# Value projection of layer 1 moved ahead of query and key

### What is the reference?

```python
def _qkv(x, w, b):
    q, k, v = jnp.split(x @ w + b, 3, axis=-1)
...
mod = jax.nn.silu(cond) @ w_ada + b_ada      # shift, scale, gate for mixer and experts
hp = _modulate(yp, sm_p, cm_p)               # x * (1 + scale) + shift
qp, kp, vp = _qkv(hp, na_w_qkv[j], na_b_qkv[j])
op = _merge_heads(_context_attention(qp, kp, vp)) @ na_w_out[j] + na_b_out[j]
...
yp = _layer_norm(DEEPNORM_ALPHA * yp + gm_p * op, ln_g[i, 0], ln_b[i, 0])
```

### What does the change do?

The two value weight blocks (`qkv_4`, `qkv_5`) are requested ahead of the others, and the value groups are numbered and computed ahead of the query groups. Value groups wait only for the token tile they read. VectorE modulates tile 2 after the affine step of tile 0, and evicts the six value groups ahead of the query groups and the dot rows. The bias row `bv` is loaded when the experts of layer 0 have ended, with a semaphore of its own. The transposes of the context keys wait for the key evictions.

```diff
--- before.py
+++ after.py
@@ -42,8 +42,8 @@
 DOT_ROWS = [4 * len(pieces) for pieces in DOTS]
 LOAD_ORDER = ["cond0", "cond1", "cond2", "cond3", "in_0", "sb0", "dot0_4", "in_1", "dot0_5", "dot0_6", "in_2", "dot0_7", "in_3", "dot0_8",
               "in_4", "dot0_9", "cond4", "in_5", "dot0_10", "cond5", "cond6", "out0", "moe0", "cond7", "cond8",
-              "sb1", "qkv_0", "dot1_4", "dot1_5", "qkv_1", "dot1_6", "dot1_7", "qkv_2", "dot1_8", "dot1_9", "qkv_3", "dot1_10", "dot1_11",
-              "qkv_4", "qkv_5", "out1", "moe1"]
+              "qkv_4", "qkv_5", "sb1", "qkv_0", "dot1_4", "dot1_5", "qkv_1", "dot1_6", "dot1_7", "qkv_2", "dot1_8", "dot1_9", "qkv_3",
+              "dot1_10", "dot1_11", "out1", "moe1"]
 LAST_DOTS = [f"dot{l}_{DOTS[l][-1]}" for l in range(DEPTH)]
 PIECES = {"out0": OUT_W, "out1": OUT_W, "moe0": MOE_W, "moe1": MOE_W}
 W_AT, W_SLOT, W_COUNT, W_PREV = {}, [], [], []
@@ -94,7 +94,7 @@
                   ("cond4", 1), ("in_5", 4), ("cond4_sum", 1), ("cond5", 1),
                   ("ut", 6), ("cond5_sum", 1), ("cond6", 1), *[(f"dft{n}", 2) for n in range(6)], ("cond6_sum", 1),
                   ("inv", 8), ("gm0", 4), *ending(0),
-                  ("cond7", 1), ("cond8", 1), ("cond7_sum", 1), ("cond8_sum", 1), ("xm1_0", 2), ("xm1_1", 2), ("xm1_2", 2), ("qk", 16), ("v", 6), ("kctx", 2), ("gm1a", 2), ("gm1b", 2), *ending(1)]:
+                  ("cond7", 1), ("cond8", 1), ("cond7_sum", 1), ("cond8_sum", 1), ("xm1_0", 2), ("xm1_1", 2), ("xm1_2", 2), ("v", 6), ("qk", 16), ("kctx", 2), ("gm1a", 2), ("gm1b", 2), *ending(1)]:
     G_AT[_name] = _at
     _at += _n
 
@@ -364,8 +364,8 @@
         expert_done = [sem(f"expert_done{l}") for l in range(DEPTH)]
         group_ready = sem("group_ready")
         evacuated = [sem(f"evacuated{b}") for b in range(8)]
-        first_in, x_in, filt_in, rows_in, rows_moe_in, moe_in, att_in, dft_in = (
-            sem(n) for n in ("first_in", "x_in", "filt_in", "rows_in", "rows_moe_in", "moe_in", "att_in", "dft_in"))
+        first_in, x_in, filt_in, rows_in, rows_moe_in, moe_in, att_in, bv_in, dft_in = (
+            sem(n) for n in ("first_in", "x_in", "filt_in", "rows_in", "rows_moe_in", "moe_in", "att_in", "bv_in", "dft_in"))
         scond_ready, mod_ready, scond_zero = sem("scond_ready"), sem("mod_ready"), sem("scond_zero")
         cond_sum_ready = sem("cond_sum_ready")
         sb_ready, dot_done = sem("sb_ready"), sem("dot_done")
@@ -594,7 +594,7 @@
                 load(W_AT["out0"] + s, A["hy_w_out"][0][:, s * 512:(s + 1) * 512], 8)
             experts(0)
             for name in LOAD_ORDER[LOAD_ORDER.index("cond7"):LOAD_ORDER.index("out1")]:
-                if name == "qkv_1":
+                if name == "dot1_4":
                     rows_after_experts(0)
                 load_named(name)
             for s in range(OUT_W):
@@ -723,11 +723,12 @@
             load_beta(0)
             moe_side(0)
 
+            pool.wait_ge(acc_ready, 1)
+            row_to_all(bv[:], A["na_b_qkv"][:, 2 * D:3 * D], D).then_inc(bv_in, 16)
             pool.wait_ge(ln_done, TT * 2)
             pool.dma_start(kctxT[:], A["cache_kT"].rearrange("(k p) t -> p k t", p=128)).then_inc(att_in, 16)
             pool.dma_start(vctx[:].rearrange("t (h d) -> t h d", d=DH),
                            A["cache_v"][0, 0].rearrange("h t d -> t h d")).then_inc(att_in, 16)
-            row_to_all(bv[:], A["na_b_qkv"][:, 2 * D:3 * D], D).then_inc(att_in, 16)
             pool.wait_ge(rows_landed, 1)
             nc.gpsimd.memset(bm[:, :, :, SAMPLE:], 0.0).then_inc(pad_ready, 1)
 
@@ -1139,9 +1140,17 @@
             turn_tile("xm1_1", x_block, 1)
             pe.wait_ge(norm_done, 2 * TT + 6)
             turn_tile("xm1_2", x_block, 2)
-            for t in range(TT):
-                for h in range(2):
-                    wait_evacuated(pe, G_AT[f"xm1_{t}"] + h)
+            for h in range(2):
+                i = W_AT[f"qkv_{4 + h}"]
+                wait_weights(pe, i)
+                w = w_view(i, 8, 512)
+                for t in range(TT):
+                    for half in range(2):
+                        wait_evacuated(pe, G_AT[f"xm1_{t}"] + half)
+                    out = bank(G_AT["v"] + TT * h + t)
+                    for k in range(KT):
+                        last = mm(out[:, :], hT[:, k, t * 128:(t + 1) * 128], w[:, k, :], k == 0, k == KT - 1)
+                    last.then_inc(group_ready, 1)
             for s in range(4):
                 i = W_AT[f"qkv_{s}"]
                 wait_weights(pe, i)
@@ -1152,25 +1161,16 @@
                         last = mm(out[:, 0:TOK], w[:, k, f * 128:(f + 1) * 128], hT[:, k, :], k == 0, k == KT - 1)
                     last.then_inc(group_ready, 1)
             for h in range(2):
-                i = W_AT[f"qkv_{4 + h}"]
-                wait_weights(pe, i)
-                w = w_view(i, 8, 512)
-                for t in range(TT):
-                    out = bank(G_AT["v"] + TT * h + t)
-                    for k in range(KT):
-                        last = mm(out[:, :], hT[:, k, t * 128:(t + 1) * 128], w[:, k, :], k == 0, k == KT - 1)
-                    last.then_inc(group_ready, 1)
-
-            for h in range(2):
                 out = bank(G_AT["kctx"] + h)
                 for j in range(4):
+                    wait_evacuated(pe, G_AT["qk"] + KT + 4 * h + j)
                     last = nc.tensor.transpose(out[:, j * 128:(j + 1) * 128], kT[:, 4 * h + j, 0:128], ident[:])
                 last.then_inc(group_ready, 1)
             pe.wait_ge(mod_ready, 5)
             gates("gm1a", 1, 16, (0,))
             gates("gm1b", 1, 16, (1,))
             wait_all_evacuated(pe, G_AT["out1_00"])
-            pe.wait_ge(att_in, 48)
+            pe.wait_ge(att_in, 32)
 
             units = TT * PAIRS
 
@@ -1970,12 +1970,20 @@
             modulate_lower("xm1_0", 1, 0, 8, 0)
             modulate_lower("xm1_0", 1, 0, 8, 0, 1)
             modulate_lower("xm1_1", 1, 0, 8, 1)
-            modulate_lower("xm1_2", 1, 0, 8, 2)
             dve.wait_ge(rows_moe_in, 32)
             for t in range(TT):
+                if t == 1:
+                    modulate_lower("xm1_2", 1, 0, 8, 2)
                 wait_group(dve, G_AT[f"xm1_{t}"] + 1)
                 affine_g(t, rows_moe)
                 affine_b(t, rows_moe[:, 2, :])
+            dve.wait_ge(bv_in, 16)
+            for n in range(6):
+                g = G_AT["v"] + n
+                h, t = divmod(n, TT)
+                hs = slice(h * 512, (h + 1) * 512)
+                wait_group(dve, g)
+                v.tensor_tensor(tok[:, t, hs], ps[bank_of(g)][:, :], bv[:, hs], ALU.add).then_inc(evacuated[g % 8], 1)
 
             for j in range(KT):
                 g = G_AT["qk"] + j
@@ -1988,13 +1996,6 @@
                 dot_row(1, r)
             cond_done(1, 16, 48, None)
             v.memset(credit[:, 4:5], 0.0).then_inc(mod_ready, 1)
-            dve.wait_ge(att_in, 48)
-            for n in range(6):
-                g = G_AT["v"] + n
-                h, t = divmod(n, TT)
-                hs = slice(h * 512, (h + 1) * 512)
-                wait_group(dve, g)
-                v.tensor_tensor(tok[:, t, hs], ps[bank_of(g)][:, :], bv[:, hs], ALU.add).then_inc(evacuated[g % 8], 1)
             for c, name in enumerate(("gm1a", "gm1b")):
                 for h in range(2):
                     g = G_AT[name] + h
```

### What did one profiled run look like?

How to read it: one execution, slowest core, us unless ns; L and a number is a source line. 1 busy time by engine, 2 the same in 40 slices (tenths; PEclk the granted TensorE clock), 3 DMA queues, 4 the chain that set the end, 5 groups by cost and what they waited for, 6 DMA issues and landing times.

```text
span 1089.6 us, 25741 instructions
## 1 busy us (share of the span) xinstructions
PE 1019.7 (94%) x10516; PEld 612.0 (56%) x10516; DVE 594.8 (55%) x1393; ACT 207.3 (19%) x497; POOL 318.6 (29%) x427
## 2 busy tenths in 40 slices
PE   8999999999899999999989999899979999999773
PEld 2545556565556666666555554575455666666442
DVE  6447897774743333333479991685574333333226
ACT  3142233002310000000240100562331000000002
POOL 1200000510145555555210000354014555555332
PEclk9999999999899999999989999699999999999997
DMA  9963467371999999999996886432096996999991
GB/s 331 402 240 116 176 251 289 127 273 75 350 397 406 406 405 406 357 406 406 369 367 255 327 302 235 149 103 69 10 364 257 407 406 263 383 402 405 406 356 58
DMA packets 101832, 319.00 MB, mean 293 GB/s; under 512 B 8417, under 2 KB 12705, under 8 KB 101377
## 3 DMA queue, kind: packets, MB, share of 16 engines
q1 hardware_dynamic: 91858, 299.65, 71.8%
q0 software_dynamic: 5776, 17.30, 4.7%
q10 hardware_dynamic: 4128, 1.05, 0.4%
HBM read 312.22 MB, written 5.77 MB: 292 GB/s over the span
## 4 chain that ended last, share of the span: by engine, by line
PE 78%; DVE 8%; DMA 6%; SPq 2%; POOL 2%; issue 2%; ACT 2%; DVEq 0%; ACTq 0%; POOLq 0%
PE bank L764 75%; DMA ring<-in_moe_w_down 4%; SPq L497 2%; POOL P L738 1%; PE bank L1203 1%; DVE st L1957 1%; DVE P L2017 1%; DVE hT L1735 1%; DMA group_row<-token_rows,rows_now 1%; DMA row_beta<-in_ln_b 1%; ACT x L1363 1%; PE bank L959 0%; DVE x L1761 0%; DVE x L2062 0%; PE bank L823 0%
## 5 line engine op out<-in xcount | busy, mean ns | idle before, releaser
L764 PE MATMUL bank<-ring,xgT 128*32 128x256 f32 x4224 | 243.0, 381 | 7.6 <-DMA ring<-in_moe_w_up 5.4
L764 PE MATMUL bank<-hT,ring 128*128 128x384 f32 x640 | 208.9, 489 | 2.1 <-DVE hT L1735 2.1
L764 PEld LDWEIGHTS bank<-ring,xgT 128*32 128x32 f32 x4224 | 146.2, 110 | 86.5 <-issue 8.6
L1922 DVE TENSOR_TENSOR he<-sa,bank 128x128 f32<-128x128 f32 x66 | 19.0, 288 | 297.6 <-ACT sa L1409 297.6
L764 PEld LDWEIGHTS bank<-hT,ring 128*128 128x128 f32 x640 | 122.2, 191 | 88.3 <-issue 5.3
L1559 DVE CUSTOM_DVE_ANT_0 ring<-ring,ring 128x1024 f32<-128x1024 f32 x120 | 146.8, 1224 | 4.6 <-PE bank L764 1.0
L764 PE MATMUL bank<-ring,heT 128*32 128x256 f32 x2112 | 129.0, 385 | 8.7 <-DMA ring<-in_moe_w_down 8.7
L764 PE MATMUL bank<-yg,ohT 32*128 32x256 f32 x1632 | 107.3, 391 | 3.4 <-DVE yg L1951 2.9
L764 PEld LDWEIGHTS bank<-ring,heT 128*32 128x32 f32 x2112 | 63.3, 110 | 64.4 <-issue 31.4
L718 POOL TENSOR_TENSOR yg<-ysb,gate_s 128x256 f32<-128x256 f32 x128 | 90.8, 731 | 19.5 <-ACT ysb L1414 12.0
L764 PEld LDWEIGHTS bank<-yg,ohT 32*128 32x128 f32 x1632 | 74.5, 184 | 36.4 <-issue 26.3
(11 more groups left out here) (279 smaller groups left out, 1108.0 us busy)
## 6 DMA issues: line engine op xcount, KB each, us to landing
ring<-in_moe_w_up SPq DMA_DIRECT2D x64, 2048.0 KB, 21.6
ring<-in_moe_w_down SPq DMA_DIRECT2D x32, 2048.0 KB, 18.5
ring<-in_k_ada SPq DMA_DIRECT2D x15, 2048.0 KB, 7.9
ring<-in_w_ada SPq DMA_DIRECT2D x9, 2048.0 KB, 14.6
ring<-in_na_w_qkv SPq DMA_DIRECT2D x6, 2048.0 KB, 11.7
ring<-in_hy_w_in SPq DMA_DIRECT2D x5, 2048.0 KB, 12.6
ring<-in_hy_w_out SPq DMA_DIRECT2D x2, 2048.0 KB, 13.6
ring<-in_na_w_out SPq DMA_DIRECT2D x2, 2048.0 KB, 9.6
```

Source lines behind the costliest of these rows:

```text
L764: return nc.tensor.matmul(out, lhsT, rhs, start=first, stop=last)
L1922: v.tensor_tensor(he[:], sa[:], ps[0][:, 128:256], ALU.mult).then_inc(S["he_ready"], 1)
```

### How fast was the old version?

| what | before |
|---|---|
| median of 3 runs | 1092.55 us (1089.73 to 1093.05) |
| the profiled execution | 1091.67 us, span 1089.6 us |
| PE busy | 1019.7 us (94%) |
| DVE busy | 594.8 us (55%) |
| ACT busy | 207.3 us (19%) |
| POOL busy | 318.6 us (29%) |
| chain that ended last | PE 78%, DVE 8%, DMA 6% |
| HBM traffic | 292 GB/s over the span |

### Faster or slower?

New time over old: 1.0055, so slower.

The changed kernel takes 1098.11 us (1097.79 to 1099.31 over 5 runs) against 1092.55 us (1089.73 to 1093.45, 5 runs): 1.0055 of the time before, 95% interval 1.004 to 1.007. On a second occasion, beside other runs, it measured 1096.78 us, ratio 1.0053 (1.003 to 1.0075). The profiled execution took 1098.11 us, its span is 1096.0 us.

The account below looks back on a forecast made before the run. TensorE was taken to bound layer 1 between experts and attention; now value ends 595.4, query group adds 5.1, VectorE's 86.4 us stream ends 687.0, gates 4.7: scores at 691.7, 6.4 us later. Forecast 1099.0 us, range 1095.5 to 1102.0.

Parts of the forecast that it names:

- The mechanism: Layer 1 projections: VectorE's stream can't start until the value groups are over, so TensorE waits for the last dot row.
- The first projection starts 2.1 us earlier: Layer 1, behind the experts: TensorE no longer waits for tile 2's modulation before its first projection, starting 2.1 us earlier.
- The VectorE stream keeps its length of 86.4 us and begins with the first query group: qT evictions and dot rows: starting after value (595.4) and the first query group (5.1 us), they end at 687.0.
- the 1.9 us of slow first passes: Start of the value stage: the first 38 TensorE passes take some 1.9 us more, added to 41.4 us of value.
- TensorE waits about 8 us ahead of the gates: Behind the key transposes: TensorE is done near 679 and waits 8 us for the last dot row at 687.0.
- Gates and copies take 4.7 us, perhaps a little more for the clock: Between dot rows and first scores: 4.7 us, giving 691.7 instead of 685.29, perhaps a little more for a lower clock.
- Everything behind shifts: From the first scores on: everything moves 6.4 us later, and nothing there looks able to give it back.
- The loads should keep up: Loads in the new order: they should keep up; no size given.

### Why was the prediction right?

The forecast was 1099.0 us, slower; the change measured 1098.11 us, 5.6 us above the kernel before. The mechanism was right and decided the outcome; two terms of the sum were off by 1.8 us each, and that they cancelled is luck.

**Main cause.** The dot rows, VectorE's products that make the gates, stand behind the query evictions in its program. With the value groups in front, that stream of 86.4 us begins 33 us later and ends after TensorE has finished the keys. TensorE then waits 8.17 us for it. With 8 of the 32 rows moved into the value stage, where VectorE was idle, that wait is gone, and the ratio to the kernel before fell from 1.0055 (1.004 to 1.007) to 1.0018 (1.0003 to 1.0033). With two rows moved it shrank to 3.10 us, by the 5.1 us that two rows take.

- *The first projection starts 2.1 us earlier.* Measured 2.3 us (12.67 instead of 14.93 us after the first conditioning matmul behind the experts). Giving this up again, with the eight rows moved, cost 3.9 us of kernel time, of which the trace puts 2.3 on the start itself. Tile 2 was modulated at 562.4 us, about 4 us ahead of the first value group that reads it.
- *The VectorE stream keeps its length of 86.4 us and begins with the first query group.* It ran from 599.52 to 685.94 us, 86.4 us. The forecast put its end at 687.0, which is 147.7 us after the first conditioning matmul; it came at 145.9, 1.8 us sooner. The term behind this is the 1.9 us of slow first passes, which the sum added on top and which hardly appeared: the value stage took 41.61 us where 43.3 were forecast. The prediction took that term from a trace in which TensorE had waited 2.06 us just ahead, and the change removes that wait. In the first 2.0 us of the first projection the granted clock was 0.50 before and 0.87 in the changed kernel. With a wait of 2.11 us put back (and eight rows moved) the value stage took 43.13 us; in the eight traces without it, between 41.44 and 42.39, so the wait is not all of it.
- *TensorE waits about 8 us ahead of the gates.* It waited 8.17 us.
- *Gates and copies take 4.7 us, perhaps a little more for the clock.* They took 6.6 us (686.06 to 692.64), 1.8 more. This was the term that was under-sized. With TensorE kept busy during the wait by products whose results are overwritten, the gates took 3.84 us instead of 5.58, at a granted clock of 1.00; after the wait it was 0.50 in the first 1.9 us of them. By the Trainium skill, page "TensorE: Matmul & The Clock Gate", section "What's actually happening", the throttled clock is the default and activity releases it. These two traces agree.
- *Everything behind shifts.* The first scores moved by 6.6 us and the output projection by 6.6. Behind it 1.0 us was given back. The two misses, 1.8 us too much and 1.8 us too little, cancelled in the 6.6.
- *The loads should keep up.* For the projections they did. Behind them the forecast saw too little: the prediction named one wait, and the change had made three, of which two were hidden. With the keys last, the store of `new_v` goes out 1.7 us ahead of that of `new_k`, and ScalarE is held for 9.4 us instead of 0.4 in issuing the second. And the expert weights that used to go out during the value stage now go out within 9 us, ahead of the attention's biases. Neither costs time while the dot rows end last: storing `new_v` early alone gave nothing (ratio 1.0074, 1.005 to 1.0098). With the rows moved, the store ended last, and TensorE waited 7.29 us behind it (ratio 1.0018); with rows and store moved, the biases did, holding VectorE for 7.3 us (1.0030, not told apart from 1.0018); with the first three biases also asked for ahead of the expert weights the kernel took 1088.20 us, 0.9967 of the time before, beside 1096.78 us for the change. With its side work moved along, the order value first is thus worth about 0.3%, and the three waits around it cost about 0.9%. Whether these moves would gain anything in the old order was not tried; its trace shows none of the three waits.

### What carries over to other kernels?

When groups change places on one engine, list everything that the last group of the old order used to cover: here the value stage covered the tail of VectorE's stream, a store, and the weights of the experts that follow. Move the side work along with the order. And expect waits in a stack: removing the one that ends last shows the next, so after each fix read again which wait ends last instead of adding up the expected gain.

### What did the runs show of the hardware?

- What a wait of TensorE cost in clock did not follow its length. After 8.17 us idle the 32 passes of the gates took 5.58, 5.93 and 6.33 us in three traces; after only 3.10 us idle they took 6.78 us, with a granted clock of 0.55 over them (one trace). After 0.43 us idle they took 3.84 us, and without a wait 3.74.
- Issuing a DMA from ScalarE can block it for long. The store of `new_k` (0.5 MB) took 0.38 us to issue when `new_v` had been stored 14.6 us or more earlier, and 9.4 to 9.6 us when it had been stored 1.7 us earlier, with expert weights asked for in the same microseconds. Before, `new_v` had landed after 3.9 us, before `new_k` was issued; in the changed kernel it landed only after 24.7 us. By the Trainium skill, page "DMA: Bandwidth & Descriptors", section "Issuing engines are not separate DMA queues", transfers of all issuing engines run on the same 16 DMA engines and interleave. The slow landing, at a DMA share of 1.00, agrees with that. The weights alone don't make the issue long, since it fell to 0.38 us with them in flight and the store of `new_v` moved ahead of the key evictions. Whether two stores in a row would do it without the weights was not tried.
